# Norms' root and reciprocal on a quarter of the tokens per partition strip, spread by masked products; VectorE scales and shifts two chunks of the first router

## What was changed

The second product of a norm now writes each quarter of the tokens to its own strip of 32 partitions, so that root and reciprocal act on 64 columns (128 for 512 tokens) instead of 256 (512). Four further products with a mask of one strip each (`strips_spread`) bring the reciprocals back to all partitions in a PSUM bank, from which VectorE multiplies. In the first router VectorE multiplies both halves of a chunk in one instruction, and scales and shifts the last two chunks (OWN) by itself; ScalarE does the other six, both halves of a chunk one after the other. Counts of fillers change at three places. The diff, with headings put in for the parts of the file:

```diff
+    put("groups", (i[:, None] // 32 == np.arange(4)[None, :]) / 32)
...
+        OWN = 2
@@ TensorE: norm(), new functions @@
                     sums(lo, hi)
                     if hi == 4:
-                        sum_quarters(n)
+                        strip_sums(n)
...
+            def strip_sums(n):
+
+                w = n // 4
+                norms[0] += 1
+                got("proj", use["proj"])
+                b = claim("proj")
+                for g in range(4):
+                    last = pe.matmul(b[32 * g:32 * g + 32, 0:w], cst("share").to_broadcast([P, 32]),
+                                     root[:, 1, g * w:(g + 1) * w], start=True, stop=True)
+                last.then_inc(filled["proj"], 1)
+                mark["norm", norms[0]] = use["proj"]
+
+            def strips_spread(n):
+
+                w = n // 4
+                spreads[0] += 1
+                pe.wait_ge(strips_ready, spreads[0])
+                b = claim("outp")
+                for g in range(4):
+                    last = pe.matmul(b[:, g * w:(g + 1) * w], cst("groups")[:, g:g + 1].to_broadcast([P, P]),
+                                     rstd[:, 0:w], start=(g == 0), stop=(g == 3))
+                last.then_inc(filled["outp"], 1)
@@ TensorE: where the spread is called @@
             norm(h1, S)(0, 4)
+            strips_spread(S)
             for _ in range(3):
                 pe.matmul(bank["score"][0][:, :], ident, const[:, 0:512], start=True, stop=True)
...
                     out_projection(h1, S, slot_out)
+                    strips_spread(S)
                     modulation()
...
@@ TensorE: first_router @@
-                ready = mixer_input()
+                ready = mixer_input(KC - OWN)
+                at_work(2)
+                strips_spread(n)
                 at_work(8)
                 b = claim("proj")
                 for k in range(KC):
                     q = 32 * (k % 4)
-                    ready(k)
+                    if k < KC - OWN:
+                        ready(k)
+                    else:
+                        pe.wait_ge(h_own, 2 * (k - KC + OWN) + 2)
                     last = pe.matmul(b[q:q + 32, 0:n], router_w[:, k, :], h[:, k, :], start=(k < 4), stop=(k >= 4))
@@ TensorE: end of last_router; odd mixer @@
-                at_work(5)
+                at_work(6)
...
             norm(h2[:, :, S:T2], S)(0, 4)
+            strips_spread(S)
             mixed_turned(3)
-            at_work(4)
+            at_work(3)
...
                 if c == 0:
                     norm(h2[:, :, 0:S], S)(0, 4)
+                    strips_spread(S)
@@ ScalarE @@
             def rms_root(n):
                 evac(root[:, 1, 0:n], n=n)
-                evac(root[:, 0, 0:n], ACT.Sqrt, n, scale=1.0 / D, bias=EPS)
+                evac(root[:, 0, 0:n // 4], ACT.Sqrt, n // 4, scale=1.0 / D, bias=EPS)
...
-                for i, s in enumerate((1, 0) if n == T2 else (0,), at):
-                    for c in range(KC):
-                        xn[0] += 1
-                        act.wait_ge(xn_ready, xn[0])
+                for c in range(KC if n == S else KC - OWN):
+                    xn[0] += 1
+                    act.wait_ge(xn_ready, xn[0])
+                    for i, s in enumerate((1, 0) if n == T2 else (0,), at):
                         v = h[:, c, i * S:(i + 1) * S]
                         ins = act.activation(v, v, ACT.Identity, scale=gain[:, l, which, s, c:c + 1],
                                              bias=mod[:, l, 24 * which + c, s:s + 1])
-                        if s == 0:
-                            ins.then_inc(h_ready, 1)
+                    ins.then_inc(h_ready, 1)
@@ VectorE: rms, and its users @@
-                for lo in range(0, n, S):
-                    cols = slice(lo, lo + S)
-                    step(dve.reciprocal(rstd[:, cols], root[:, 0, cols]))
-                    yield cols
+                dve.reciprocal(rstd[:, 0:n // 4], root[:, 0, 0:n // 4]).then_inc(strips_ready, 1)
+                return take("outp")
+
+            def rms_used(b):
+
+                dve.tensor_copy(strips_end[:, :], b[:, 0:1]).then_inc(drained["outp"], 1)
...
-                next(rms(S))
+                b = rms(S)
                 for c in range(KC):
                     dve.scalar_tensor_tensor(out=h1[:, c, :], in0=x_lat[:, c, :], scalar=col_of("norm_g", l * KC + c),
-                                             in1=rstd[:, 0:S], op0=ALU.mult, op1=ALU.mult).then_inc(h_ready, 1)
+                                             in1=b[:, 0:S], op0=ALU.mult, op1=ALU.mult).then_inc(h_ready, 1)
+                rms_used(b)
...
             def normalise(h, n):
-                for cols in rms(n):
-                    x = x_of(T2 - n + cols.start)
+
+                b = rms(n)
+                if n == S:
                     for c in range(KC):
-                        dve.tensor_tensor(h[:, c, cols], x[:, c, :], rstd[:, cols], ALU.mult).then_inc(xn_ready, 1)
+                        dve.tensor_tensor(h[:, c, :], x_lat[:, c, :], b[:, 0:S], ALU.mult).then_inc(xn_ready, 1)
+                else:
+                    halves = lambda t: t.rearrange("p (s t) -> p s t", s=2)
+                    for c in range(KC - OWN):
+                        dve.tensor_tensor(halves(h[:, c, :]), x_both[:, :, c, :], halves(b[:, :]), ALU.mult
+                                          ).then_inc(xn_ready, 1)
+                    own = [(c, i, h[:, c, i * S:(i + 1) * S]) for c in range(KC - OWN, KC) for i in range(2)]
+                    for c, i, v in own:
+                        ins = dve.scalar_tensor_tensor(out=v, in0=x_both[:, i, c, :], scalar=gain[:, 0, 1, 1 - i, c:c + 1],
+                                                       in1=b[:, i * S:(i + 1) * S], op0=ALU.mult, op1=ALU.mult)
+                    step(ins)
+                    for c, i, v in own:
+                        dve.tensor_scalar(v, v, mod[:, 0, 24 + c, 1 - i:2 - i], None, ALU.add).then_inc(h_own, 1)
+                rms_used(b)
```

More of the change, by code:

```diff
@@ L83 @@
 CONST, _o = {}, 0
-for _n, _w in (("ident", P), ("rot1", P), ("halves", P), ("share", 1), ("ones", P), ("late", P), ("early", P),
+for _n, _w in (("ident", P), ("rot1", P), ("halves", P), ("share", 1), ("groups", 4), ("ones", P), ("late", P), ("early", P),
                ("chunk", 3 * P), ("cos1", S), ("sin1", S), ("cos2", S), ("sin2", S), ("bucket", 3 * P),
@@ L362, in build @@
         head_inv = sb("head_inv", [P, 4, HEADS])
+        strips_end = sb("strips_end", [P, 1])
         head_sq_out = arena[:, 19472:19984].rearrange("p (t d) -> p t d", t=4)
@@ L512, in build @@
         weighted = sem("weighted")
+        strips_ready = sem("strips_ready")
+        h_own = sem("h_own")
         mixed = sem("mixed")
@@ L795, in sum_quarters, with mixer_input @@
                 mark["norm", norms[0]] = use["proj"]
-            def mixer_input():
-                base = KC * h_n[0]
-                h_n[0] += 1
+            spreads = [0]
+            def strip_sums(n):
[17 more added lines that the diff above has]
+                last.then_inc(filled["outp"], 1)
+            def mixer_input(count=KC):
+                base = h_n[0]
+                h_n[0] += count
                 return lambda k: pe.wait_ge(h_ready, base + k + 1)
@@ L3254, in _ @@
             add_mixed(3)
-            for cols in rms(S):
-                for c in range(KC):
-                    dve.tensor_tensor(h2[:, c, 0:S], x_ctx[:, c, :], rstd[:, cols], ALU.mult).then_inc(xn_ready, 1)
+            b = rms(S)
+            for c in range(KC):
+                dve.tensor_tensor(h2[:, c, 0:S], x_ctx[:, c, :], b[:, 0:S], ALU.mult).then_inc(xn_ready, 1)
+            rms_used(b)
             cos2 = cst("cos2").unsqueeze(1).to_broadcast([P, 2, S])
@@ L3532, in block_load @@
                 elif i == 4:
-                    sp.wait_ge(xn_ready, (3 * 2 - 1) * KC)
+                    sp.wait_ge(xn_ready, 4 * KC - OWN)
                 elif i == 6:
```

## The computation

```python
def _rmsnorm(x, g):                 # rms_norm is the same, EPS = 1e-6
    xf = x.astype(jnp.float32)
    y = xf * lax.rsqrt(jnp.mean(xf * xf, axis=-1, keepdims=True) + NORM_EPS)
    return (y * g.astype(jnp.float32)).astype(x.dtype)

def modulate(x, g, shift, scale):
    return rms_norm(x, g) * (1 + scale) + shift

# first block, per layer:   h = _rmsnorm(x, norm_g[l]);  p = _split(h @ w_in[l])
# first router:             h = modulate(x, norm_ffn_g[0], sh2, sc2) for latent and context
def moe(h, router_w, router_b, w1, w3, w2):
    scores = jax.nn.sigmoid((h @ router_w).astype(jnp.float32))
    ...
    for e in range(N_EXPERTS):
        y = y + comb[:, e:e + 1] * ((jax.nn.silu(h @ w1[e]) * (h @ w3[e])) @ w2[e])
    return y
# odd mixer:                h = modulate(x, norm_mix_g[1], sh1, sc1) for latent and context
```

## Baseline

| | before |
|---|---|
| median of 3 runs | 1470.89 us (1470.38 to 1473.85) |
| the profiled execution's own time | 1470.03 us |
| its span in the trace | 1468.4 us |
| mean granted clock | 0.998 |
| PE (TensorE products) busy | 1418.0 us, 97% |
| DVE (VectorE) busy | 511.4 us, 35% |
| ACT (ScalarE) busy | 351.2 us, 24% |
| POOL (GpSimd) busy | 121.1 us, 8% |
| chain that ended last, by engine | PE 86%, DVE 6%, ACT 4%, DMA 2% |

### Its profile

The page is one execution under the profiler, slowest core; times in us unless marked ns, Lnnn a source line. Parts: engine busy times, 40 slices in busy tenths (PEclk is TensorE's granted clock), DMA queues, the critical chain, the costliest instruction groups (busy, mean ns, idle before and its releaser), DMA issues.

```text
span 1468.4 us, 25139 instructions
## 1 busy us (share of the span) xinstructions
PE 1418.0 (97%) x10517; PEld 962.5 (66%) x10517; DVE 511.4 (35%) x1273; ACT 351.2 (24%) x819; POOL 121.1 (8%) x170
## 2 busy tenths in 40 slices
PE   7999999999999999999989999999989999999998
PEld 5887678876745667556448999998655676433332
DVE  1715415254355157155151111111066533122222
ACT  2322312223231133164040000000052333111110
POOL 0310100101410000221002000000112001000000
PEclk9999999999999999999999999999999999999999
DMA  9573953738968210639227999999786144999996
GB/s 290 161 236 109 308 148 107 250 103 265 280 198 275 87 58 30 218 115 373 101 92 290 326 398 399 398 399 399 277 299 238 58 156 188 412 420 420 421 421 253
DMA packets 174357, 366.30 MB, mean 249 GB/s; under 512 B 20445, under 2 KB 138968, under 8 KB 149568
## 3 DMA queue, kind: packets, MB, share of 16 engines
q1 hardware_dynamic: 157568, 323.23, 60.8%
q0 software_dynamic: 9872, 28.81, 6.0%
q10 hardware_dynamic: 6832, 13.06, 2.4%
HBM read 344.67 MB, written 20.40 MB: 249 GB/s over the span
## 4 chain that ended last, share of the span: by engine, by line
PE 86%; DVE 6%; ACT 4%; DMA 2%; issue 2%; POOL 1%; ACTq 0%; POOLq 0%; DVEq 0%
PE ps_proj L718 29%; PE ps_outp L718 7%; PE ps_score L1410 5%; PE ps_outp L1410 5%; PE ps_proj L1410 5%; PE ps_outp L1507 4%; PE ps_proj L1470 4%; PE ps_score L1470 4%; PE ps_outp L1323 3%; PE ps_outp L1525 2%; PE ps_proj L837 1%; PE ps_score L887 1%; PE ps_proj L956 1%; PE ps_proj L1229 1%; PE ps_score L1323 1%
## 5 line engine op out<-in xcount | busy, mean ns | idle before, releaser
L718 PE MATMUL ps_proj<-h_t,ring 128*128 128x256 f32 (+1 forms) x1168 | 313.0, 425 | 5.6 <-ACT h_t L2114 2.3
L718 PEld LDWEIGHTS ps_proj<-h_t,ring 128*128 128x128 f32 x1168 | 219.3, 190 | 91.8 <-issue 66.7
L718 PE MATMUL ps_proj<-ring,h_t 128*128 128x256 f32 x448 | 100.2, 381 | 0.5 <-ACT arena L2464 0.5
L718 PEld LDWEIGHTS ps_proj<-ring,h_t 128*128 128x128 f32 x448 | 84.2, 190 | 15.0 <-issue 4.1
L1924 ACT ACTIVATE arena<-ps_proj 128x512 f32<-128x512 f32 (+2 forms) x57 | 32.8, 576 | 237.2 <-PE ps_proj L718 217.5
L1410 PE MATMUL ps_proj<-ring,arena 128*32 128x384 f32 (+1 forms) x1440 | 82.0, 379 | 0.9 <-DVE arena L3177 0.8
L1410 PEld LDWEIGHTS ps_proj<-ring,arena 128*32 128x32 f32 x1440 | 80.9, 110 | 2.5 <-DVE arena L3177 1.0
L1410 PE MATMUL ps_outp<-ring,arena 128*32 128x384 f32 (+2 forms) x1200 | 81.2, 423 | 1.3 <-DVE arena L3189 1.3
L1410 PE MATMUL ps_score<-ring,arena 128*32 128x128 f32 (+1 forms) x1440 | 81.9, 380 | 0.0
L1410 PEld LDWEIGHTS ps_score<-ring,arena 128*32 128x32 f32 x1440 | 77.8, 110 | 2.6 <-issue 2.3
L1410 PEld LDWEIGHTS ps_outp<-ring,arena 128*32 128x32 f32 x1200 | 62.3, 110 | 15.0 <-DVE arena L3189 1.8
(11 more groups left out here) (465 smaller groups left out, 2089.6 us busy)
## 6 DMA issues: line engine op xcount, KB each, us to landing
ring<-in_ada_w SPq DMA_DIRECT2D x48, 1024.0 KB, 6.2
ring<-in_output_blocks SPq DMA_DIRECT2D x42, 1024.0 KB, 10.9
ring<-in_gate_blocks SPq DMA_DIRECT2D x40, 1024.0 KB, 9.6
ring<-in_up_blocks SPq DMA_DIRECT2D x38, 1024.0 KB, 11.3
ring<-in_w_in SPq DMA_DIRECT2D x30, 1024.0 KB, 6.7
arena<-in_gate_blocks SPq DMA_DIRECT2D x13, 1024.0 KB, 15.3
ring<-in_even_w_in SPq DMA_DIRECT2D x12, 1024.0 KB, 6.9
arena<-in_up_blocks SPq DMA_DIRECT2D x11, 1024.0 KB, 17.6
```

Of the source, the lines that this page charges most:

```text
L718: last = pe.matmul(out, w, a, start=(i == 0), stop=(i == len(pairs) - 1))
```

## A guess before measuring

TensorE, busy for 97% of the span, was taken as the bound, so only its next real product's start counts. Terms 2.5 + 1.0 + 1.4 + 2.1 - 0.7 = +6.3 us gave 1477.2 us, range 1472.0 to 1480.5.

## On the chip

The kernel now needs 0.56% more time.

| | before | changed |
|---|---|---|
| median | 1470.89 us (1470.30 to 1473.85, 5 runs) | 1480.89 us (1479.33 to 1481.44, 5 runs) |
| ratio of the runs | | 1.0056, 95% interval 1.0038 to 1.0075 |
| the profiled execution's own time | 1470.03 us | 1480.89 us |
| its span | 1468.4 us | 1479.3 us |
| mean granted clock of the profiled execution | 0.998 | 0.995 |

The kernel became slower: 10.0 us by the medians, 8 us by the ratio (0.0056 of 1470.89). The forecast had +6.3 us, and its range ended at 1480.5: the median of the changed kernel lies 0.4 us above that, and 1470.89 times the ratio (1479.1) inside.

The account below looks back on a forecast made before the run.

Parts of the forecast that it names:

- The reciprocal falls to 0.5 us, a spread costs about 1.05: 256-token norms: reciprocal on 64 columns instead of 256 falls from 1.75 to 0.5 us; four added products cost TensorE 1.05.
- First mixer +2.5: Program start: three fillers that began at 11.39 without waiting now wait for the spread at a low clock, +2.5 us.
- Second mixer +1.0: Modulation products that ran beside the reciprocal now follow the spread; projection starts at 207.6 instead of 206.59, +1.0 us.
- The long transfer wait behind the first two places shifts instead of absorbing: 7.2 us transfer wait at 357 starts when TensorE frees the buffer, so it moves later and hides no delay.
- Odd mixer's latent norm +1.4: Turns and three fillers follow a spread ending near 1082.4, so the projection starts at 1086.0: +1.4 us.
- Context norm +2.1: Odd mixer: projection that began at 1093.82 waits for reciprocal and spread, to 1096: +2.1 us.
- First router -0.7: Inputs end near 751.7 instead of 753.3, but eight fillers start after the spread at 744.6; gains only 0.7 us.
- The sixth filler of the last router fits in an idle gap: Last router: the added filler fits in idle TensorE time; no term for it in the sum.
- mixers' sum: The forecast's slips at four 256-token norms: 2.5 at the start, then 1.0, 1.4 and 2.1 us.

Follow-up runs that it names:

- one filler at the start: Changed kernel with five fillers in the last router and one filler product instead of three behind the first spread: 1476.52 us, ratio 1.0022.
- the router's part alone: Kernel before plus only the first router's changes (strips, one reciprocal for both halves, VectorE's two chunks, fillers around it), five fillers at the end: 1469.38 us, ratio 0.9984.

## Review

### Why the forecast had the side right and the size too small

The main cause: at the four norms of 256 tokens the change takes time from VectorE and ScalarE, which were not what TensorE waited for, and puts four products that wait for the reciprocal (the spread) into TensorE's queue, ahead of work that had covered root and reciprocal. With the first router put back as it was and five fillers in the last router, these four norms alone took 1478.44 us against 1471.01 (ratio 1.0039, interval 1.0024 to 1.0054). With all strips and spreads kept and five fillers in the last router, the kernel took 1477.90 us; with fewer fillers behind two spreads and the modulation products ahead of a third it took 1473.56. So of 6.9 us above the kernel before 4.3 came back by the place and number of covering products alone; by the ratios (1.0043 and 1.0010, each to its own runs of the kernel before) it is 4.9 of 6.3.

A filler is a product whose result nobody reads; each is two passes. Lag is how much later a product starts in the changed kernel's trace than the same product in the trace before; a low stretch is one in which the granted clock stands at half. Point by point, for a forecast of +6.3 us with 1480.5 as the top of the range, where the median was 1480.89 and the ratio gives 1479.1:

- *The reciprocal falls to 0.5 us, a spread costs about 1.05.* Right: 0.55 and 1.05 to 1.10 us at the full pace; the spread at the start of the program took 1.97. The estimate for the spread came from eight passes on 16 columns that took 1.04 us.
- *First mixer +2.5, since the fillers wait for the spread at a low granted clock.* The lag was 2.50 us, and the reason holds in this pair of traces: the passes of the fillers started 0.85 us apart instead of 0.43. The profile prints a granted clock of 1.00 for this stretch, but only because the trace holds no record of the clock there: its first record, at the full clock, begins at 17.94 us, and from there the passes start 0.45 us apart. Before, the first record begins at 15.19. In the trace of the changed kernel with five fillers in the last router it begins at 10.43: the same six passes took 2.79 us, and the projection started at 15.19, 0.7 us behind the 14.50 and 14.51 of two traces with the old start whose first records begin at 12.00 and 10.53. So the term holds for an execution that starts slowly, and is about 0.7 for one that does not; how many of the timed runs were of which kind is not known. The fillers at the start could be cut without harm: with one filler and a slow start the projection started at 15.33.
- *Second mixer +1.0.* It was 0.57 (from 2.50 to 3.07). The sum over strips took 0.32 us, where it had taken 0.70, so everything behind it came earlier. The eight passes start in two groups of four, 0.006 us apart within a group, each 0.22 to 0.24 us long. By the Trainium skill, "TensorE: Matmul & The Clock Gate", Part 3 (packing small matmuls), products whose outputs lie in different 32-partition strips run at the same time; the trace agrees, by these starts.
- *The long transfer wait behind the first two places shifts instead of absorbing.* It shifted: the four loads of w_out were issued from 360.30 us instead of 357.20. But TensorE then waited 2.15 us for them instead of 1.62, and the lag rose by 0.6. This wait added 0.3 to 0.7 us in all five traces with the four norms changed and nothing in the two others. The forecast had no term for it, and why the loads take longer is open.
- *Odd mixer's latent norm +1.4.* From the first turn of the gathered rows to the projection the lag rose by 2.4 us, but the six filler passes and the turns ran at the low clock there (4.06 us where six passes take 2.74 at the full one). In the trace with five fillers in the last router, where the clock was at its full level here, the lag rose by 0.1, and with one filler at the start by 0.5. Less the lag ahead of the norm, the spread ended near 1081.5 and 1081.9 in these two, where the forecast had 1082.4. So the term was too large and its place was filled by the clock.
- *Context norm +2.1.* 1.65 us, from 6.31 to 7.96, and 1.65 again in the two traces just named. This one nothing covers: the projection itself stands behind the spread.
- *First router -0.7.* This is the term that was furthest off. It gained 1.9 us (lag from 5.38 to 3.50). With the router's part alone the lag fell by 1.9 too, and the kernel took 1469.38 us, ratio 0.9984, interval 0.9972 to 0.9996. The gain comes from ScalarE: before, it released the router's products one by one, sixteen passes in 4.40 us, one pair for each activation, and they take 1.92 us once all inputs are there. What was sized wrong is the moment from which that can be had. The forecast let the eight fillers start at 744.6 on the time scale of the trace before, and so the products at 751.6; less the lag of 5.38 us they started at 743.8 and 750.8. These 0.8 us are most of the 1.2 that the term lacks; the rest is not traced.
- *The sixth filler of the last router fits in an idle gap.* It fits, and the clock stayed up: the lag fell from 8.0 to 6.5 us. What the forecast missed is what follows from that. The weight loads follow TensorE and the row scatter follows VectorE, whose chain did not move. The first load came 2.37 us behind the first scatter instead of 3.73, the scatter took until 17.4 us after its start instead of 14.3, ScalarE stood at its end, with the activations behind it that empty TensorE's banks, and TensorE waited 2.7 us for these. In all eight traces a distance of 2.4 us goes with a wait of 1.6 to 2.7 us, and one of 3.7 to 4.0 with none; two of those with the wait have five fillers, so the filler is one way to it and not the only one. By the Trainium skill, "DMA: Bandwidth & Descriptors", section on queues, rings and completion order, each DMA engine takes the queues with work in turn; the trace agrees in so far as scatter and loads are in flight together, on queues 0 and 1, and the scatter ends later. What the filler costs in the whole time is not settled: the kernel before with six took 1472.24 us, ratio 1.0013, interval 0.9998 to 1.0028.
- *Not in the forecast: low clock elsewhere.* Mean granted clock was 0.9950 over the changed kernel's five runs and 0.9964 over 31 of the kernel before. If TensorE is busy throughout, that is (0.9964 - 0.9950) x 1479, about 2 us, an estimate from these means. It goes with the four norms: in all five kernels that have them changed the mean is 0.9950 to 0.9956, and it is 0.9964 to 0.9978 in the kernel before, with six fillers in the last router or with the router's part alone. The stretches do not lie at fixed places (near 370, 1073, 1086 and 1271 in the changed kernel, near 411, 656 to 663, 1066, 1090 and 1250 in the one with the old router), and which wait brings each on is not shown.

The spread ended earlier than forecast at all four places behind the start, by 0.2 to 1.0 us. Part of this is one omission: the forecast shortened root and reciprocal, but not the sum over strips that feeds them, which took 0.32 us instead of 0.70 on 256 tokens, and 0.42 instead of 1.12 on the router's 512.

So direct terms of 2.5 + 0.6 + 0.5 + 1.65 - 1.9, about 3.4 us, taking the latent norm at 0.5, explain less than half of the 8 to 10 us measured. In the one pair of traces compared, the longer wait for w_out, low clock, in part at the same norms, and the wait behind the last router's scatter make the rest. That the forecast came near is in part luck: its mixers' sum was too large by about 1.8 us, its router's gain too small by 1.2, and none of the last three items was in it.

### What to carry to other kernels

Making a step shorter on engines that wait is worth what it takes off the next product of the engine that never waits; look at where the new products stand in that engine's queue, and place them behind all work that is ready, or cut the fillers by what they add. Where products are released one by one by a slower engine, count what their own time would be once all inputs are there: that was the gain that lasted here. Where an engine waits for a transfer to end, all that stands behind the wait in its queue waits too, so a transfer that ends 3 us later can stop an engine that does not need its data. Here a filler won 1.4 us of lag and the later end of the scatter lost 1.8 in the kernel before with six fillers.

### What the runs showed of the hardware

- At the start of the program a pass of 512 columns took 0.85 us in some executions (4.99 us for six) and 0.43 to 0.47 in others (2.79), while the profile printed a granted clock of 1.00 for both. The trace holds no record of the clock before its first one, which lay between 10.4 and 18.0 us in the eight traces and was at the full clock; a stretch without a record is printed as full. The passes go from 0.85 to 0.43 to 0.45 us where it begins (at 17.94 us in the changed kernel, near 15.2 before), so at the start of a program the pace of the passes is the better sign. By the Trainium skill, "TensorE: Matmul & The Clock Gate", Part 1, the array's clock is throttled by default and activity releases it; the passes of both traces agree.
- VectorE's reciprocal took 0.55, 0.95, 1.75 and 3.35 us on 64, 128, 256 and 512 columns: 6.2 us per 1000 columns and about 0.15 us fixed. A product of two tensors on 256 columns took 0.35 us.
- Four products of 64 or 128 columns into four 32-partition strips took 0.32 to 0.42 us in all, and four with 128-column weights 1.05 to 1.10, nearly the same for 16, 64 and 128 columns. Those in strips start 0.006 us apart in groups of four, the others 0.11, as do the loads of their weights.
